# Mixture-of-experts loop: gathered tokens as the stationary operand, 512 columns of weights moving, and weights kept for later groups of the same expert

### What does this kernel compute?

```python
# h: 1024 x 1024 tokens; gates: softmax of the 4 largest router logits of each token
def expert_block(xb, e):                       # xb: up to 128 tokens of expert e
    hgu = xb @ w_gate_up[e] + b_gate_up[e]     # 1024 -> 2048
    gate = jnp.minimum(hgu[:, :1024], 7.0)
    up = jnp.clip(hgu[:, 1024:], -7.0, 7.0)
    act = (up + 1.0) * (gate * jax.nn.sigmoid(1.702 * gate))
    return act @ w_down[e] + b_down[e]         # 1024 -> 1024
y = segment_sum(expert_block(...) * gate_of_token, token)
x = layer_norm(2 ** 0.25 * x + g2 * y, ln2_g, ln2_b)   # g2: a row of adaLN
```

### Which lines change?

- Gate/up: the turned tokens are now stationary, and 512 columns of weights move. One PSUM bank gets 256 gate and 256 up features for 128 tokens (tokens on partitions); four banks hold the 2048.
- Bias can no longer be a value per partition. It is read by a broadcast DMA into all partitions (`bias`, 12 KB in each of 128 partitions, in two loads) and added by VectorE with 512 columns at a time; clip, product with the sigmoid and so on work on 256 columns.
- The activations have tokens on partitions, so TensorE turns them (`turn_act`, 8 transposes in four pairs) and ScalarE copies them from PSUM (`move_act`) ahead of the down product. The down product gives tokens on partitions at once, and the transposes of y are gone. `results` adds the bias and multiplies by gate and g2 (now a row, `g2row`).
- Weights and biases are loaded only when a group is the first of its expert (`fresh`); other engines wait on counts of loads from a new row of `gtab`.
- SyncE no longer waits for the gathered x before it loads the second chunk. The last two adaLN pieces are computed as rows rather than as columns.

```diff
@@ -155,16 +154,15 @@
         slotpat = near[:].rearrange("p h n -> p (h n)").bitcast(I32)
 
         xg = xarea[:, 0:D]
-        ysb = xarea[:, 3 * D:4 * D]
-        xT = harea[:, 0:KT * GROUP].rearrange("p (k n) -> p k n", k=KT)
-        actT = harea[:, KT * GROUP:2 * KT * GROUP].rearrange("p (k n) -> p k n", k=KT)
-        yT = harea[:, 6144:6144 + 2 * GROUP].rearrange("p (i n) -> p i n", i=2)
-        et = xarea[:, 6 * D:6 * D + 4 * GROUP].rearrange("p (i n) -> p i n", i=4)
-        eg = et[:, 0:2, :]
-        eu = et[:, 2:4, :]
-        es = ubuf[:].rearrange("p i n -> p (i n)")[:, 0:4 * GROUP].rearrange("p (i n) -> p i n", i=4)
-        esig = es[:, 0:2, :]
-        eprod = es[:, 2:4, :]
+        actn = xarea[:, D:2 * D]
+        eb = xarea[:, 2 * D:3 * D].rearrange("p (i n) -> p i n", i=2)
+        esig = xarea[:, 3 * D:3 * D + HALF].rearrange("p (i n) -> p i n", i=2)
+        yb = xarea[:, 4 * D:5 * D].rearrange("p (i n) -> p i n", i=2)
+        ysb = xarea[:, 5 * D:6 * D].rearrange("p (i n) -> p i n", i=2)
+        bias = harea[:, 0:3 * D]
+        xT = harea[:, 6 * D:7 * D].rearrange("p (k n) -> p k n", k=KT)
+        actT = harea[:, 7 * D:8 * D].rearrange("p (k n) -> p k n", k=KT)
+        g2row = ubuf[:, 2, 0:D]
         wslot = [ring[:, i, :].rearrange("p (k n) -> p k n", k=KT) for i in range(6)]
         zeros = harea[:, 4 * D:6 * D]
 
...
@@ -349,22 +347,24 @@
                 sp.wait_ge(h2_ready, t + 1)
                 sp.dma_start(h2_dram[t * P:(t + 1) * P, :], h2).then_inc(h2_stored, 16)
 
+            sp.wait_ge(pads_stored, 16 * 8)
+            sp.wait_ge(ax_stored, 16 * TT)
+            sp.wait_ge(h2_stored, 16 * TT)
             sp.wait_ge(groups_ready, 1)
             with sp.Fori(0, MAX_GROUPS) as g:
-                live = sp.value_load(gtab[0:1, bass.ds(g, 1)], min_val=0, max_val=1)
+                fresh = sp.value_load(gtab[0:1, bass.ds(g + 4 * GT, 1)], min_val=0, max_val=1)
                 e = sp.value_load(gtab[0:1, bass.ds(g + 2 * GT, 1)], min_val=0, max_val=E - 1)
-                with sp.If(live > 0):
-                    for c in range(6):
-                        if c == 1:
-                            sp.wait_ge(x_here, g + 1)
-                            sp.sem_inc(sp_waited, 1)
-                        if c < 4:
-                            sp.wait_ge(gu_psum, 8 * g + 2 * c + 2)
-                        else:
-                            sp.wait_ge(dn_psum, 8 * g + 4 * (c - 4) + 4)
-                        sp.dma_start(ring[:, c, :],
-                                     (w_gu[bass.ds(e, 1), c] if c < 4 else w_dn[bass.ds(e, 1), c - 4])
-                                     .rearrange("a p n -> (a p) n")).then_inc(w_loaded[c], 16)
+                with sp.If(fresh > 0):
+                    for c in range(4):
+                        sp.wait_ge(gu_psum, 4 * g + c + 1)
+                        sp.dma_start(ring[:, c, :], w_gu[bass.ds(e, 1), c].rearrange("a p n -> (a p) n")).then_inc(w_loaded[c], 16)
+                    sp.wait_ge(gu_read, 4 * g + 4)
+                    sp.dma_start(bias[:, 0:2 * D], b_moe[bass.ds(e, 1), 0:2 * D].rearrange("a n -> (a n)").partition_broadcast(P)).then_inc(bgu_loaded, 16)
+                    for h in range(2):
+                        sp.wait_ge(dn_psum, 2 * g + h + 1)
+                        sp.dma_start(ring[:, 4 + h, :], w_dn[bass.ds(e, 1), h].rearrange("a p n -> (a p) n")).then_inc(w_loaded[4 + h], 16)
+                    sp.wait_ge(yb_step, 2 * g + 2)
+                    sp.dma_start(bias[:, 2 * D:3 * D], b_moe[bass.ds(e, 1), 2 * D:3 * D].rearrange("a n -> (a n)").partition_broadcast(P)).then_inc(bdn_loaded, 16)
 
             sp.dma_start(rows[:, 3:5, :], lnrows[5:7].partition_broadcast(P)).then_inc(rows_loaded, 16)
             sp.wait_ge(experts_done, 1)
...
                     absorb()
                     pool.indirect_dma_start(out=acc_dram, out_offset=bass.IndirectOffsetOnAxis(ap=code_out[:, 0:1], axis=0),
-                                            in_=ysb, in_offset=None, bounds_check=2 * S - 1,
+                                            in_=ysb.rearrange("p i n -> p (i n)"), in_offset=None, bounds_check=2 * S - 1,
                                             oob_is_err=True, compute_op=ALU.add).then_inc(scattered, 16)
                     pool.wait_ge(scattered, 16 * g + 16)
                     pool.sem_inc(y_added, 1)
                     pool.sem_inc(pool_waited, 1)
             pool.sem_inc(experts_done, 1)
 
...
@@ -684,69 +680,64 @@
 
 
 
...
                 pe.wait_ge(x_here, n + 1)
                 for r in range(KT // PER_BANK):
-                    pe.wait_ge(y_ready, 8 * n + 7 + r)
+                    if r == 0:
+                        pe.wait_ge(gu_read, 4 * n + 4)
                     for i in range(PER_BANK):
-                        last = tr(ps[:, 6 + r, i * P:(i + 1) * P], xg[:, (r * PER_BANK + i) * P:(r * PER_BANK + i + 1) * P], ident[:])
+                        k = r * PER_BANK + i
+                        last = tr(ps[:, r, i * P:(i + 1) * P], xg[:, k * P:(k + 1) * P], ident[:])
                     last.then_inc(xt_psum, PER_BANK)
-                if after:
-                    down_product(n - 1, 0)
-                    down_product(n - 1, 1)
-
-            def gate_up(g):
-                pe.wait_ge(xt_ready, 8 * g + 8)
-                for j in range(KT):
-                    c, o = j // 2, (j % 2) * P
-                    if j % 2 == 0:
-                        pe.wait_ge(w_loaded[c], 16 * g + 16)
-                    pe.wait_ge(gu_read, 8 * g + j + 1)
-                    for half, b in ((0, 0), (256, 1)):
-                        for k in range(KT):
-                            last = mm(ps[:, 2 * (j % 2) + b, 0:P], wslot[c][:, k, half + o:half + o + P], xT[:, k, 0:P],
-                                      start=(k == 0), stop=(k == KT - 1))
-                    last.then_inc(gu_psum, 1)
-
-            def down_product(g, d):
-                if d == 0:
-                    pe.wait_ge(act_ready, 8 * g + 16)
-                if d % 4 == 0:
-                    pe.wait_ge(w_loaded[4 + d // 4], 16 * g + 16)
-                pe.wait_ge(yT_ready, 8 * g + 8 + d - 1)
+
+            def gate_up(g, c, loads):
+                if c == 0:
+                    pe.wait_ge(xt_ready, 8 * g + 8)
+                pe.wait_ge(w_loaded[c], loads)
+                pe.wait_ge(gu_read, 4 * g + c + 1)
                 for k in range(KT):
-                    last = mm(ps[:, 4 + d % 2, 0:P], wslot[4 + d // 4][:, k, (d % 4) * P:(d % 4 + 1) * P], actT[:, k, 0:P],
-                              start=(k == 0), stop=(k == KT - 1))
-                last.then_inc(dn_psum, 1)
-
-            def down(g):
-
-                def turn_y(d):
-                    pe.wait_ge(yT_ready, 8 * g + 8 + d + 1)
-                    if d < 2:
-                        pe.wait_ge(xt_ready, 8 * g + 16)
-                    else:
-                        pe.wait_ge(y_ready, 8 * g + 16 + d - 1)
-                    tr(ps[:, 6 + d % 2, 0:P], yT[:, d % 2, :], ident[:]).then_inc(yt_psum, 1)
-
-                turn_y(0)
-                for d in range(2, KT):
-                    down_product(g, d)
-                    turn_y(d - 1)
-                turn_y(KT - 1)
-
+                    last = mm(ps[:, c, :], xT[:, k, :], wslot[c][:, k, :], start=(k == 0), stop=(k == KT - 1))
+                last.then_inc(gu_psum, 1)
+
+            def turn_act(g, c):
+                pe.wait_ge(act_ready, 4 * g + 4 + c + 1)
+                pe.wait_ge(actT_ready, 4 * g + 4 + c - 1)
+                for i in range(2):
+                    last = tr(ps[:, 6 + c % 2, i * P:(i + 1) * P], actn[:, (2 * c + i) * P:(2 * c + i + 1) * P], ident[:])
+                last.then_inc(actT_psum, 1)
+
+            def down(g, h, loads, ks):
+                if ks[0] == 0:
+                    pe.wait_ge(w_loaded[4 + h], loads)
+                    pe.wait_ge(yb_step, 2 * g + h + 1)
+                pe.wait_ge(actT_ready, 4 * g + 4 + ks[-1] // 2 + 1)
+                for k in ks:
+                    last = mm(ps[:, 4 + h, :], actT[:, k, :], wslot[4 + h][:, k, :], start=(k == 0), stop=(k == KT - 1))
+                if ks[-1] == KT - 1:
+                    last.then_inc(dn_psum, 1)
 
             pe.wait_ge(entry_ready, 2)
-            pe.sem_inc(gu_psum, 8)
-            pe.sem_inc(dn_psum, 8)
+            pe.sem_inc(gu_psum, 4)
+            pe.sem_inc(dn_psum, 2)
+            pe.sem_inc(actT_psum, 4)
             pe.wait_ge(groups_ready, 1)
             turn_x(0)
             with pe.Fori(0, MAX_GROUPS) as g:
                 live = pe.value_load(gtab[0:1, bass.ds(g, 1)], min_val=0, max_val=1)
                 with pe.If(live > 0):
-                    gate_up(g)
-                    turn_x(g + 1, True)
-                    down(g)
+                    loads = pe.value_load(gtab[0:1, bass.ds(g + 5 * GT, 1)], min_val=16, max_val=16 * E)
+                    gate_up(g, 0, loads)
```

(189 more changed lines are left out.)

19 lines of the change are left out of this document (7 added, 12 removed).

### What did one profiled run look like?

How to read it: one execution, slowest core, us unless ns; L and a number is a source line. 1 busy time by engine, 2 the same in 40 slices (tenths; PEclk the granted TensorE clock), 3 DMA queues, 4 the chain that set the end, 5 groups by cost and what they waited for, 6 DMA issues and landing times.

```text
span 3208.6 us, 58300 instructions
## 1 busy us (share of the span) xinstructions
PE 2833.7 (88%) x21818; PEld 2544.4 (79%) x21819; DVE 1028.3 (32%) x3177; ACT 525.3 (16%) x1100; POOL 265.3 (8%) x313
## 2 busy tenths in 40 slices
PE   6889887894599999999999999999999999999991
PEld 5355554542599999999999999999999999999991
DVE  2343336246222322222322222222222222222234
ACT  3021122022011111111111111111111111111111
POOL 0000000024200000000000000000000000000001
PEclk9989897996799999999999999999999999999996
DMA  5000103611788888887888888888888788888753
GB/s 218 0 20 20 46 23 120 247 53 40 278 302 279 290 285 281 290 285 272 289 286 279 290 285 281 288 278 282 288 285 283 286 279 281 290 282 284 286 203 118
DMA packets 76066, 727.56 MB, mean 227 GB/s; under 512 B 16996, under 2 KB 17800, under 8 KB 35464
## 3 DMA queue, kind: packets, MB, share of 16 engines
q1 hardware_dynamic: 52600, 676.19, 57.7%
q0 software_dynamic: 16384, 50.42, 6.0%
q10 hardware_dynamic: 7056, 0.61, 0.2%
HBM read 680.74 MB, written 46.44 MB: 227 GB/s over the span
## 4 chain that ended last, share of the span: by engine, by line
PE 82%; DVE 7%; issue 4%; DMA 3%; ACT 2%; POOL 1%; POOLq 0%; DVEq 0%; SPq 0%; ACTq 0%
PE ps L707 43%; PE ps L718 22%; PE ps L567 3%; PE ps L668 3%; PE ps L551 2%; PE ps L573 2%; PE ps L730 1%; DMA ring<-in_w_ada_dram 1%; PE ps L505 1%; PE ps L612 1%; DVE sm L988 1%; PE ps L598 1%; POOL slot_dram L429 1%; PE ps L586 1%; ACT harea L850 1%
## 5 line engine op out<-in xcount | busy, mean ns | idle before, releaser
L707 PE MATMUL ps<-harea,ring 128*128 128x128 f32 x12288 | 1392.7, 276 | 59.3 <-issue 58.3
L707 PEld LDWEIGHTS ps<-harea,ring 128*128 128x128 f32 x12288 | 1383.7, 193 | 68.5 <-issue 68.5
L718 PE MATMUL ps<-harea,ring 128*128 128x128 f32 x6144 | 730.2, 276 | 39.2 <-DVE harea L1163 39.2
L718 PEld LDWEIGHTS ps<-harea,ring 128*128 128x128 f32 x6144 | 712.3, 192 | 50.7 <-DVE harea L1163 50.7
L1167 DVE TENSOR_SCALAR xarea<-ps,bex 128x128 f32<-128x128 f32 x384 | 134.8, 351 | 958.5 <-PE ps L707 958.5
L1195 DVE TENSOR_TENSOR xarea<-ps,code_out 128x128 f32<-128x128 f32 x384 | 112.1, 292 | 620.8 <-PE ps L730 620.8
L842 ACT ACTIVATE ubuf<-xarea 128x128 f32<-128x128 f32 x384 | 119.1, 310 | 1035.6 <-DVE xarea L1167 1035.1
L850 ACT ACTIVATE harea<-ps,bdg,mod 128x128 f32<-128x128 f32 x384 | 175.5, 457 | 620.7 <-PE ps L718 620.7
L480 POOL DMA_INDIRECT acc_dram<-xarea,code_out x48 | 77.8, 1620 | 819.4 <-DVE xarea L1195 786.1
L1169 DVE TENSOR_SCALAR xarea<-ps,bex 128x128 f32<-128x128 f32 x384 | 131.5, 343 | 0.0
L730 PE MATMUL ps<-ident,harea 128*128 128x128 f32 x384 | 107.2, 279 | 24.7 <-ACT harea L850 24.7
(11 more groups left out here) (190 smaller groups left out, 1526.9 us busy)
## 6 DMA issues: line engine op xcount, KB each, us to landing
ring<-in_w_gu_dram SPq DMA_DIRECT2D x192, 2048.0 KB, 7.7
ring<-in_w_dn_dram SPq DMA_DIRECT2D x96, 2048.0 KB, 8.1
ring<-in_w_ada_dram SPq DMA_DIRECT2D x12, 2048.0 KB, 8.9
ring<-in_w_head_dram SPq DMA_DIRECT2D x4, 1536.0 KB, 6.3
xarea<-in_x_dram SPq DMA_DIRECT2D x2, 2048.0 KB, 10.6
ring<-in_w_out_dram SPq DMA_DIRECT2D x2, 2048.0 KB, 9.2
h_dram<-harea SPq DMA_DIRECT2D x4, 1024.0 KB, 7.2
acc_dram<-harea SPq DMA_DIRECT2D x4, 1024.0 KB, 12.6
```

The lines of the kernel that those rows point to most:

```text
L707: last = mm(ps[:, 2 * (j % 2) + b, 0:P], wslot[c][:, k, half + o:half + o + P], xT[:, k, 0:P], start=(k == 0), stop=(k == KT - 1))
L718: last = mm(ps[:, 4 + d % 2, 0:P], wslot[4 + d // 4][:, k, (d % 4) * P:(d % 4 + 1) * P], actT[:, k, 0:P], start=(k == 0), stop=(k == KT - 1))
```

### How fast was the old version?

| | |
|---|---|
| Median of 3 runs | 3212.04 us (3209.08 to 3212.9) |
| The profiled execution | 3210.38 us, span 3208.6 us |
| TensorE busy | 2833.7 us, 88% of the span |
| VectorE, ScalarE, GpSimd busy | 1028.3, 525.3, 265.3 us |
| Gate/up product (L707) | 12288 passes, 43% of the chain that ended last |
| Down product (L718) | 6144 passes, 22% of that chain |
| Transposes of x (L692) and of y (L730) | 392 and 384 |
| First gate/up pass | at 837.1 us |
| DMA | 727.56 MB, mean 227 GB/s |
| A 2 MB chunk of gate/up weights | 7.7 us from issue to landing (median of 192) |

### Faster or slower?

The edit saved 4.4% of the run time.

The changed kernel takes 3070.59 us (median of 4 runs, 3066.14 to 3073.91) against 3212.47 us for the kernel before: ratio 0.956, 95% interval 0.9548 to 0.9572. That is 142 us, 4.4%. The profiled executions differ by 3208.6 - 3069.1 = 139.5 us of span.

What follows compares the result with a forecast made beforehand. TensorE was taken to bound the expert loop at 48.0 us a group; products save 1.1, waits add 0.2, hand-overs save 0.2: net 1.1 us over 48 groups, 53 us off 3212, so 3160 us, between 3120 and 3205.

Steps and rivals of the forecast that it cites:

- the start stays: TensorE, start of each group in the expert loop: its idle time of 1.24 us remains after the change.
- The new waits: TensorE, before x is turned (0.8 us) and before the last two down steps (0.7 us): about 0.2 us more a group.
- hand-overs between y transposes and products: TensorE, within a group: sixteen small hand-overs vanish, for perhaps 0.2 us.
- The products: TensorE, gate/up and down: 96 passes of 512 columns replace 384 of 128, 43.0 to 41.9 us, about 1.1 us a group.
- Weights: DMA in the expert loop: reuse removes about a third of weight traffic but by itself gives nothing, as DMA bounds nothing.
- a group with fresh weights: A group with a fresh expert: 1.6 MB more broadcast biases, DMA busy from 0.81 to 0.92; it should still fit.
- The strongest way to the other side: TensorE's clock: two pauses let it fall in every group, 1.8 us each, +86 us, 3245 us; slower given 0.07.

### Why was the prediction wrong: the loop's turn went under the queued passes?

The forecast was 3160 us in a range of 3120 to 3205, 53 us faster. It is 3070.6 us, 142 us faster: the direction was right, the gain was 2.7 times as large.

**The main cause of the result** is two things of like size on TensorE, which bounds the expert loop before and after. A group takes 44.77 instead of 47.92 us: its products 1.68 us less (43.06 to 41.38) since 512 columns move per pass, and the rest 1.47 us less (4.86 to 3.39): the pause at the start of a group and the wait just before it, 1.75 us together, are gone, and the waits inside a group grew by 0.22 us. 48 groups make that 81 and 71 us. Another 6.6 us went with four falls of the granted clock that followed those pauses; 15 us are given back at the start of the loop, and about 3 us in the first and the last group.

**The step that failed: "the start stays".** I read 1.24 us of idle time at each start, which the profile puts down to "issue", as a fixed price of the loop, and left it in the sum. It is a walk of the sequencer through a branch, a register load and the next waits, and costs only what the queue doesn't cover. The old order ended a group on a transpose that waited for ScalarE, so the walk began with one transpose left in the queue: 1.22 us idle, and 0.51 us for ScalarE ahead of it. The new order ends on 20 down passes behind no unmet wait. Three runs show it. With one wait, for the last down product, added at the end of a group the changed kernel took 3211 us and idled 2.6 us at each start, where it had idled 0 (that this is the time of the kernel before is a coincidence: the products stayed as short as the change had made them). In the kernel before, with nothing changed but that the last transpose of y came after the next group's first tile, the time was 3169 us, with the last two so moved 3134 us, ratio 0.9765. In the first the pause stayed at 1.27 us, as the turn had grown to 2.6 us by an If and a register load of its own, in the second it fell to 0.48 us. So 77 us are to be had without wider passes, without reuse and with the old operands.

**The new waits** were put at 0.8 us (for VectorE's read of the last bank) and 0.7 us (for ScalarE's copy); they are 0.57 and 0.47 us. With these, waits of 2.57 us a group become 1.04, where the forecast had them grow by 0.2. The 0.2 us that I gave to hand-overs between y transposes and products didn't show: apart from waits and products a group took 2.29 us before and 2.35 after.

**The products: right mechanism, mis-sized.** Forecast 1.1 us a group, measured 1.68. I divided the 13.98 us of 32 passes in an earlier projection, first start to last end, by 32, 0.437 us; in the loop, from start to start, 32 take 13.73 us, 0.429 each, or 0.107 us per 128 columns against 0.112 for a pass of 128. With the gate/up passes alone cut to 128 columns the kernel took 3122 us, 53 us more. That four times fewer weight loads bring only 4% of the products' time is because the loads already ran beside the passes: in the kernel before, gate/up's 12288 loads filled 1383.7 us, 112.6 ns apart, like its passes. The Trainium skill, "TensorE: Matmul & The Clock Gate", section "LDWEIGHTS (loading the stationary operand)", has P columns load in about P / 1.2 ns, so 107 ns for 128, an estimate from the page. The profile's records of these loads last 193 ns on average and overlap; what lies near the page's figure is their spacing.

**Weights: right.** The forecast gave the reuse nothing. With every group's weights and biases loaded again the kernel took 3065 us, ratio 0.9551 against 0.956, with DMA busy 0.91 of the time; the forecast for a group with fresh weights was 0.92.

**The strongest way to the other side didn't come.** It was that the two new pauses let the clock fall in every group, at 1.8 us each, 86 us in all. The price was read from a group in which the clock did fall, and such a group measured 1.65 us more; but it was one of only four in 48, and they were the kernel before's. In the changed kernel, with pauses of 0.57 and 0.47 us, the clock never fell from 858 to 3008 us. So falls of the clock at a group's start do occur, but they went with the change instead of coming with it: 6.6 us in its favour.

**Not foreseen: the start of the loop.** The diff takes away SyncE's wait for the gathered tokens, and I gave it no term. The first gate/up pass comes at 852.4 instead of 837.1 us, because 14 MB of loads stand beside the last slot writes, the first codes and the first gather, which land in 12.7, 5.8 and 11.5 us instead of 6.1, 2.1 and 4.5. With the wait put back the first pass was at 837.9 us, but late biases held the first group up by 5.9 us and the clock fell in that wait. The kernel took 3064 us (ratio 0.9545, interval 0.9529 to 0.9561); another that starts without the wait, with weights loaded for every group, took 3065. So that the wait moves the first pass is shown, a gain in the whole time isn't.

### What carries over to other kernels?

Idle time put down to "issue" at the turn of a loop is not a fixed price: look at what the engine's last unmet wait in the body is, and how long the passes queued behind it run. Put the wait ahead of long work (here, move a small dependent transpose past the next tile), and the branch and register loads cost nothing, as in the changed kernel; with one at the very end they cost 1.2 us a turn in the kernel before and 2.6 us in the changed kernel. When a wait is dropped from a queue of loads, ask what small transfer on the critical path it used to protect.

### What did the runs show of the hardware that I had not expected?

- At the end of a group TensorE's sequencer stood 17 float32 passes ahead of the array, 33 records with their weight loads: in the changed kernel, in it with one wait added at the end of a group (there as it came to that wait), and in the kernel before with two transposes moved. So what the queue covers scales with the length of a pass: 17 x 0.43 = 7.3 us with 512 columns, 17 x 0.112 = 1.9 us with 128, estimates from these spacings. The Trainium skill gives TensorE a queue of 64 ("TensorE: Matmul & The Clock Gate", section "Architectural detail: the array is 16× 32×32, not 1× 128×128"); at these points the traces show 17 passes or 33 records, and for this code the measurement decides.
- The granted clock fell to 0.50 for 3.4 us in 4 of 48 groups of the kernel before, each time 1.3 us after a start that had followed a wait of 0.5 us, one transpose and a pause of 1.2 us, and in 5 groups of the changed kernel with the added wait, which paused 2.6 us at each start, there from 0.5 us before the pause's end on. In the kernel before with one transpose moved (a pause of 1.27 us without the 0.5 us wait ahead of it) and with two moved (0.48 us) it never fell from 840 to 3060 us. Why it fell in those groups and not in others isn't shown.
- One turn of a loop with an If on a table value took TensorE's sequencer 1.5 us, of which a register load was 0.3 us and the compare-and-branch at the loop's end 0.21 us; one more register load with its moves made it 2.2 us. The Trainium skill puts a compare-and-branch at about 108 ns ("Advanced Engine Details and Errata", section "Control Flow Timing"); the two in this turn took 0.21 and 0.07 us.
- Loads at 339 GB/s, with DMA busy at 0.91, beside the products didn't lengthen a group by a measurable amount (500 us held 1251 passes at 241 and at 339 GB/s).
